# A gate's multiply later in VectorE's order, and seven buffers for stored keys and values

### Which function is being tuned?

```python
p = h @ w_in0                                   # q, k, v, gate z of both mixers, forget logits
s = (q @ k.T) * ATTN_SCALE + (Fq - Fk)          # fox: causal softmax with a forget bias
fo = softmax(where(causal, s, -inf)) @ v
z = (q @ k.T) * ATTN_SCALE                      # sb
after = cumsum(log_sigmoid(-z), reverse) - log_sigmoid(-z)
so = where(before, exp(log_sigmoid(z) + after), 0) @ v
mix = concatenate([fo * silu(fz), so * silu(sz)])
h = h + mix @ w_out0
u, v, z1 = split(rmsnorm(h) @ w_in1)
h = h + (u * (w_sp @ layernorm(v) + b_sp) * silu(z1)) @ w_out1
# also returned: the new keys and values of every head, logf, normalised v rows of the streams
```

### What does the change do?

A gate tile's multiply leaves dve_tile and becomes dve_gate. In VectorE's order it now stands behind the next tile of the plan (or ahead of the next gate, or ahead of a V step that is a stream step or ends a head's half, which reads gates). It counts on a semaphore of its own, s_gm, on which wait_bank, the next gate's first step on ScalarE and wait_gates now wait. From the 19th stored tile on, the copies to be stored go round seven buffers in place of three; the four new ones lie in the part of mixT that belongs to heads 6 and 7, which the last window alone writes, and there the multiply with gate number 42 first waits until their stores are through.

```diff
--- before.py
+++ after.py
@@ -196,7 +196,7 @@
 
 def on_dve(T):
     kind, g, a, i = TILE[T]
-    return kind in "KVQGSFXO" or (kind == "T" and i == 0)
+    return kind in "KVQSFXO" or (kind == "T" and i == 0)
 
 
 def on_act(T):
@@ -268,6 +268,9 @@
 assert all(SLAB_END[n_] < SLAB_END[n_ + 1] for n_ in range(31) if n_ % 4 != 3 and n_ > 2)
 GATE_TILE = [T_ for T_ in range(len(TILE)) if TILE[T_][0] == "G"]
 OUT_NO = {T_: n_ for n_, T_ in enumerate(OUT_TILES)}
+
+STG_BUF = [n_ % 3 if n_ < 18 else (n_ - 18) % 7 for n_ in range(len(OUT_TILES))]
+STG_USE = [STG_BUF[0:n_].count(STG_BUF[n_]) for n_ in range(len(OUT_TILES))]
 STREAM_DONE = [T_ for T_ in range(len(TILE)) if TILE[T_][0] == "S"]
 FROW_TILE = {(g_, a_, i_): T_ for T_, (k_, g_, a_, i_) in enumerate(TILE) if k_ == "F"}
 SUM_TOTAL = sum_
@@ -390,6 +393,7 @@
         Vg = [rC.take([128, 17, 256], BF16) for _ in range(2)]
         QT = [rC.take([128, 2, NOWN], BF16) for _ in range(2)]
         stg = [rC.take([128, 256], F32) for _ in range(3)]
+        stg += [mixT[:, 6:8, :].rearrange("p a b -> p (a b)")[:, 512 * k:512 * k + 512].bitcast(F32) for k in range(4)]
         gtmp = rC.take([128, 368], F32)
         Knb = [rC.take([128, 256], BF16) for _ in range(4)]
         Kc = rC.take([128, 8, 256], BF16)
@@ -682,7 +686,8 @@
         s_ed = sem("tile_kept_dve")
         s_ea = sem("tile_kept_act")
         s_gs = sem("gate_act_steps")
-        s_stg = [sem(f"stg{i}_stored") for i in range(3)]
+        s_gm = sem("gate_made")
+        s_stg = [sem(f"stg{i}_stored") for i in range(7)]
         s_kc = sem("cache_k_landed")
         s_vc = sem("cache_v_landed")
         s_z = sem("sb_scores_made")
@@ -707,6 +712,8 @@
         def wait_bank(pe, T):
 
             if T >= 3:
+                if TILE[T - 3][0] == "G":
+                    pe.wait_ge(s_gm, GATE_NO[T - 3] + 1)
                 if DVE_EV[T - 3]:
                     pe.wait_ge(s_ed, DVE_EV[T - 3])
                 if ACT_EV[T - 3]:
@@ -789,11 +796,6 @@
                 c0, c1 = QCH[i]
                 dve.tensor_scalar(out=QT[g % 2][:, hh, c0:c1], in0=bk[:, 0:c1 - c0], scalar1=SCALE, scalar2=None, op0=ALU.mult
                                   ).then_inc(s_ed, 1)
-            elif kind == "G":
-                c0, c1 = QCH[i]
-                dve.wait_ge(s_gs, 3 * GATE_NO[T] + 3)
-                dve.tensor_tensor(out=mixT[:, hg + hh, c0:c1], in0=bk[:, 0:c1 - c0], in1=gtmp[:, 0:c1 - c0], op=ALU.mult
-                                  ).then_inc(s_ed, 1)
             elif kind == "F":
                 k = fox_half(g, hh, i)
                 if k == 1:
@@ -807,9 +809,21 @@
                     wait_stream_done(dve, 4 * g + hh - 1)
                 dve.tensor_copy(out=KcT[:, 0, :], in_=bank_bf(T % 3)).then_inc(s_ed, 1)
 
+        def dve_gate(dve, T):
+
+            kind, g, hh, i = TILE[T]
+            c0, c1 = QCH[i]
+            hg = GROUPS[g][0] * 8 + GROUPS[g][1]
+            dve.wait_ge(s_gs, 3 * GATE_NO[T] + 3)
+            if g == 7 and GATE_NO[T] == 42:
+                for b in range(3, 7):
+                    dve.wait_ge(s_stg[b], 16 * STG_BUF.count(b))
+            dve.tensor_tensor(out=mixT[:, hg + hh, c0:c1], in0=banks[T % 3][:, 0:c1 - c0], in1=gtmp[:, 0:c1 - c0], op=ALU.mult
+                              ).then_inc(s_gm, 1)
+
         def wait_gates(dve, g, heads, chunks):
 
-            dve.wait_ge(s_ed, max(DVE_EV[GATE_OF[g, hh, c]] for hh in heads for c in chunks))
+            dve.wait_ge(s_gm, max(GATE_NO[GATE_OF[g, hh, c]] for hh in heads for c in chunks) + 1)
 
         def act_tile(act, T):
             kind, g, hh, i = TILE[T]
@@ -819,7 +833,7 @@
                 k = 3 * GATE_NO[T]
                 act.wait_ge(s_pt, T + 1)
                 if k:
-                    act.wait_ge(s_ed, DVE_EV[GATE_TILE[GATE_NO[T] - 1]])
+                    act.wait_ge(s_gm, GATE_NO[T])
                 act.activation(out=gtmp[:, 0:n], in_=bk[:, 0:n], func=AF.Exp, scale=-1.0).then_inc(s_gs, 1)
                 act.wait_ge(s_gs, k + 1)
                 act.activation(out=gtmp[:, 0:n], in_=gtmp[:, 0:n], func=AF.Ln, bias=1.0).then_inc(s_gs, 1)
@@ -835,9 +849,9 @@
                 rows = tile_rows(i)
                 act.wait_ge(s_pt, T + 1)
                 act.wait_ge(s_ed, DVE_EV[T])
-                if n >= 3:
-                    act.wait_ge(s_stg[n % 3], 16 * (n // 3))
-                act.activation(out=stg[n % 3][0:rows, :], in_=bk[0:rows, 0:256], func=AF.Copy).then_inc(s_ea, 1)
+                if STG_USE[n]:
+                    act.wait_ge(s_stg[STG_BUF[n]], 16 * STG_USE[n])
+                act.activation(out=stg[STG_BUF[n]][0:rows, :], in_=bk[0:rows, 0:256], func=AF.Copy).then_inc(s_ea, 1)
 
                 if g == 0:
                     act.wait_ge(s_ea, ACT_EV[T])
@@ -850,7 +864,7 @@
             m, h0 = GROUPS[g]
             name = out_names[m][kind == "V"]
             dst = okv[name][i * 128:(i + 1) * 128, :] if i < 8 else okv[name + "_s"]
-            eng.dma_start(out=dst[:, h0 * 128:h0 * 128 + 256], in_=stg[n % 3][0:rows, :]).then_inc(s_stg[n % 3], 16)
+            eng.dma_start(out=dst[:, h0 * 128:h0 * 128 + 256], in_=stg[STG_BUF[n]][0:rows, :]).then_inc(s_stg[STG_BUF[n]], 16)
 
         def sp_tile(sp, T):
             if T in OUT_NO and TILE[T][1]:
@@ -1311,11 +1325,26 @@
                 elif not sb:
                     act_values_fox(act, g, x)
 
+        def ends_or_stream(g, s):
+            kind, hh, base, pp = STEPS[GROUPS[g][0]][s]
+            return kind == "c" or pp == (0 if GROUPS[g][0] else 7 if base else 3)
+
         def dve_window(dve, g):
             sb = g >= 0 and g < NSB
+            gate = None
             for what, x in PLAN[g]:
+                is_gate = what == "tile" and TILE[x][0] == "G"
+                if gate is not None and (is_gate or (what == "V" and ends_or_stream(g, x))):
+                    dve_gate(dve, gate)
+                    gate = None
+                if is_gate:
+                    gate = x
+                    continue
                 if what == "tile":
                     dve_tile(dve, x)
+                    if gate is not None:
+                        dve_gate(dve, gate)
+                        gate = None
                 elif what == "N":
                     dve_norm0(dve, x)
                 elif what == "L":
@@ -2021,8 +2050,8 @@
         def _(sp):
             for g in range(-1, 8):
                 sp_window(sp, g)
-            for i in range(3):
-                sp.wait_ge(s_stg[i], 16 * 48)
+            for i in range(7):
+                sp.wait_ge(s_stg[i], 16 * STG_BUF.count(i))
             sp.wait_ge(s_lfo, 32)
             join(sp, 1)
             sp_out0(sp)
```

### Where does the old version spend its time?

The page is one execution under the profiler, slowest core; times in us unless marked ns, Lnnn a source line. Parts: engine busy times, 40 slices in busy tenths (PEclk is TensorE's granted clock), DMA queues, the critical chain, the costliest instruction groups (busy, mean ns, idle before and its releaser), DMA issues.

```text
span 2395.1 us, 49845 instructions; the slowest of 8 cores (2388.5 to 2395.1 us)
## 1 busy us (share of the span) xinstructions
PE 2297.9 (96%) x17578; PEld 1573.2 (66%) x17578; DVE 660.9 (28%) x1288; ACT 813.3 (34%) x2189; POOL 438.1 (18%) x603
## 2 busy tenths in 40 slices
PE   5899999999999999999879999999999999999998
PEld 4666767667676676767544488887666666665564
DVE  5631111111113444444443410004322211211114
ACT  3435455554654434343441144443000000001111
POOL 1022223322231011001010011114222333210000
PEclk9999999999999999999979999999999999999999
DMA  9734334443344443435677344444544655426453
GB/s 232 198 71 84 57 63 84 75 84 54 68 82 77 86 81 69 77 64 90 108 138 196 115 84 73 72 62 77 97 80 71 102 87 86 71 39 139 98 112 150
DMA packets 105001, 224.64 MB, mean 94 GB/s; under 512 B 16512, under 2 KB 41664, under 8 KB 99008
## 3 DMA queue, kind: packets, MB, share of 16 engines
q0 software_dynamic: 63936, 142.63, 37.4%
q1 hardware_dynamic: 37792, 76.43, 9.7%
q10 hardware_dynamic: 3040, 2.39, 0.3%
HBM read 327.28 MB, written 36.73 MB: 152 GB/s over the span
## 4 chain that ended last, share of the span: by engine, by line
PE 90%; DMA 3%; ACT 2%; issue 2%; DVE 1%; ACTq 0%; DVEq 0%; POOL 0%; POOLq 0%
PE bank L1708 20%; PE bank L751 14%; PE bank L758 14%; PE bank L1644 11%; PE bank L1926 10%; PE bank L1430 5%; PE bank L978 1%; PE bank L1096 1%; PE bank L1059 1%; PE bank L1066 1%; DMA arena<-w_in 1%; PE bank L1216 1%; PE bank L1218 1%; PE bank L1142 1%; DMA o_sv<-arena 1%
## 5 line engine op out<-in xcount | busy, mean ns | idle before, releaser
L1708 PE MATMUL bank<-arena 128*128 128x368 bf16 (+1 forms) x3072 | 477.6, 317 | 0.0
L758 PE MATMUL bank<-arena 128*128 128x256 bf16 (+3 forms) x3328 | 396.3, 276 | 24.0 <-ACT arena L840 13.7
L1708 PEld LDWEIGHTS bank<-arena 128*128 128x128 bf16 x3072 | 297.9, 98 | 169.4 <-issue 0.2
L758 PEld LDWEIGHTS bank<-arena 128*128 128x128 bf16 (+1 forms) x3328 | 327.0, 100 | 81.1 <-issue 32.9
L751 PE MATMUL bank<-arena 128*128 128x368 bf16 (+2 forms) x2048 | 371.4, 335 | 2.8 <-issue 1.2
L751 PEld LDWEIGHTS bank<-arena 128*128 128x128 bf16 x2048 | 197.4, 98 | 146.5 <-issue 12.1
L1644 PE MATMUL bank<-arena 128*128 128x256 bf16 (+1 forms) x2304 | 255.2, 273 | 1.5 <-DVE arena L1475 1.5
L1926 PE MATMUL bank<-arena 128*128 128x448 bf16 (+5 forms) x1440 | 250.5, 337 | 0.0
L1644 PEld LDWEIGHTS bank<-arena 128*128 128x128 bf16 (+1 forms) x2304 | 226.1, 99 | 30.3 <-issue 7.0
L1926 PEld LDWEIGHTS bank<-arena 128*128 128x128 bf16 (+1 forms) x1440 | 142.1, 99 | 108.2 <-issue 3.0
L440 POOL DMA_DIRECT2D arena<-w_in x192 | 104.2, 558 | 585.4 <-PE bank L1644 312.0
(11 more groups left out here) (181 smaller groups left out, 2299.3 us busy)
## 6 DMA issues: line engine op xcount, KB each, us to landing
arena<-w_in POOLq DMA_DIRECT2D x320, 256.0 KB, 8.0
arena<-xall SPq DMA_DIRECT2D x24, 1024.0 KB, 9.6
arena<-w_out POOLq DMA_DIRECT2D x12, 896.0 KB, 17.2
arena<-csk POOLq DMA_DIRECT2D x16, 512.0 KB, 5.3
arena<-csv POOLq DMA_DIRECT2D x16, 512.0 KB, 5.6
arena<-cfk POOLq DMA_DIRECT2D x16, 512.0 KB, 5.6
arena<-cfv POOLq DMA_DIRECT2D x16, 512.0 KB, 7.3
arena<-w_out POOLq DMA_DIRECT2D x8, 1024.0 KB, 11.6
```

Of the source, the lines that this page charges most:

```text
L758: ins = pe.matmul(out=bk[0:rows, 0:264 if n == 1 else 256], lhsT=hT[:, c, t0:t0 + rows], rhs=w[:, c, :], start=(c == 0), stop=(c == 15))
L1708: ins = pe.matmul(out=o, lhsT=slab[:, k, wc], rhs=h1T[:, k, t0:t1], start=(k == 0), stop=(k == 15))
```

### What were the times without the change?

| what | value |
|---|---|
| time, median of 3 | 2413.62 us |
| the profiled execution's own time | 2396.69 us |
| its span, slowest core | 2395.1 us |
| granted clock of TensorE, mean, all cores | 0.986 to 0.988 |
| TensorE busy | 2297.9 us (96%) |
| ScalarE, VectorE busy | 813.3 us (34%), 660.9 us (28%) |
| gate multiplies (L795) | 48, from 149.2 to 1194.9 us |
| VectorE idle before them, until ScalarE's third step (L827) | 191.4 us |
| TensorE waited for ScalarE's copy to stg (L840), whole run | 13.7 us at L758, 1.1 us at L751 |
| the same from 150 to 740 us | 1.8 us at L758, 1.1 us at L751 |

### What did the forecast say?

The prediction took TensorE to bound the kernel and summed 3 us (subtraction), 1 us (multiply) and 1 us (buffers) to 5 us, 0.2%. From executions of 2396.7 to 2413.6 us less 5 us, it forecast 2404 us, between 2387 and 2424 us.

### What happened to the run time?

The kernel now needs 0.65% less time.

The changed kernel takes 2388.46 us, before 2400.11 us in the runs beside it (medians of 21 runs each). The ratio is 0.9935, 95% interval 0.9906 to 0.9964: faster by 9 to 23 us, 12 us by the medians. Some executions of every kernel run slower, with part of the chip at a lower granted clock; the ratios leave them out, the medians do not.

A forecast was written before the change was run, and what follows sets the result against it.

The forecast's parts named there:

- TensorE is the bound, and only its waits can be won back: Whole kernel: TensorE busy 2297.9 of 2395.1 us, matmuls left alone; only its waits for VectorE or ScalarE, about 150-1248 us, winnable.
- The subtraction's waits give 3 us: Forgetting windows: of 9.1 and 5.4 us that TensorE lost to the softmax subtraction (L1164), 3 us come back.
- 1 us of the 1.6 at the multiply comes back: Forgetting windows: TensorE lost 1.6 us at L723 to the gate's multiply itself; 1 us of it was counted as won.
- the gate's bank about 10 us: At gates: the bank comes free one tile later, but TensorE needs it three tiles on, about 10 us, nearly all slack.
- About half of the subtraction's waits lie in the last window: Last attention window: about half of the 9.1 and 5.4 us lost to the subtraction, most of it behind the gates.
- Seven buffers give 1 us: Stored-tile copies after 150 us: at most the 2.9 us TensorE lost to ScalarE's copies can be won; 1 us counted.
- The strongest way to slower: All 48 gates: the held 0.53 us multiply lands before TensorE's next bank, 25 us in all, kernel 2439 us.

### Why the prediction's gain was too small

The prediction was a gain of 5 us. The time that it named, 2404 us with a range of 2387 to 2424 us, holds the measured 2388.46 us, but near its lower end and by the width of the range: it allowed for the spread of the kernel before, 2396.7 to 2413.6 us, whose median over 21 runs was then 2400.11 us. The gain, 12 us by the medians, 12.9 us by the traces and 15.6 us by the ratio 0.9935, is two to three times the forecast.

**TensorE is the bound, and only its waits can be won back.** The first half held, the second is the step that failed: it put the length of the matmuls at no change. TensorE was busy for 2290.5 us against 2297.9 us, with the same 17578 matmuls. From the first gate to the output projection, as means of the 8 cores, it was idle for 3.3 us less and busy for 9.5 us less. In the last attention window of core 0 its idle time fell by 3.5 us (20.5 to 17.0) and its busy time by 6.0 us (67.0 to 61.0).
The main cause of the measured gain is this: with the multiply behind the next tile, the softmax subtraction no longer waits for the gate's three ScalarE steps, so TensorE idles less and its clock stays up longer. Two measurements carry it. In the otherwise changed kernel with the multiply in its old place, the last window took 83.8 us, against 77.8 us with it held, and the stretches ahead 1012.2 against 1010.0 us; that is 8.2 of the 12.9 us, 3.3 us of it idle time and 4.9 us busy time. And in the kernel before, with VectorE still standing behind each gate and only 208 matmuls that nobody reads put into TensorE's waits, the window went from 87.0 to 78.4 us and the kernel to 0.9969 of its time, interval 0.9957 to 0.998. The other 4.7 us are there with the multiply still in its old place.

The Trainium skill, in "TensorE: Matmul & The Clock Gate", section "HAM oscillation — how this bites in real kernels", tells of a matmul kernel that waits 3 to 5 us for a DMA behind each tile and whose clock falls at every one of these waits, so that the cost of warming up is paid again each time. The trace agrees in part. The granted clock of the last window was 0.90 in its first 35 us and 0.74 in the rest before, and 1.00 and 0.80 after, but here falls stood behind waits of 0.97 and 1.60 us, and not behind each: with the multiply in its old place and its own semaphore the clock stayed at 1.00 behind one of 1.25 us.

**The subtraction's waits give 3 us, and 1 us of the 1.6 at the multiply comes back.** The waits for the subtraction fell by more than that, from 14.5 us (9.1 and 5.4) to 6.7 us between 740 us and the end of the attention windows. Other waits ate most of it. Those for the held multiply rose from 1.6 to 7.5 us, 5.4 us of them ahead of the last window, where the prediction counted on a fall by 1 us. Up to the last window the sum did not shrink: 11.0 us before, 11.2 us after. The prediction gave the gate's bank about 10 us until TensorE needs it; where the transposes of cached keys are the third tile after a gate, TensorE was ready for it 2.3 us after the gate's last matmul. What these windows did give is again the clock: with the gates held there and not in the last window, all stretches ahead of it took 1010.0 us, against 1012.2 us with none held.

**About half of the subtraction's waits lie in the last window.** It was 9.3 of the 14.5 us. But the window's share of the gain is larger than its waits: 9.2 of the 12.9 us that the attention windows became shorter (87.0 to 77.8 us, and 1013.7 to 1010.0 us ahead of it). It has little to fill with but the tiles of its own six gates, and its granted clock was the lowest of the kernel, 0.83 from 1145 to 1250 us. The page of before showed it as the one 7 among nines in its row of the clock, and the prediction left it out:

```profile
PEclk9999999999999999999979999999999999999999
```

**Seven buffers give 1 us.** They give nothing: with three buffers put back the last window took 78.5 us against 77.8 us, the stretches ahead 1010.0 us in both, and TensorE's waits for the copies were the same within 0.1 us. What the buffers took away, 19.0 us of ScalarE's waits for stores, was not what TensorE waited for. Its own waits for the copies after 150 us rose with the change, from 2.9 to 4.6 us.

**The semaphore of its own.** The prediction had no term for it. Put alone into the kernel before, it brought 5 us by the medians, 2395.77 against 2400.93 us, ratio 0.9983, interval 0.9971 to 0.9994, with nearly the same waits and a shorter time at low clock: 84.4 us in the last window against 87.0. As that kernel has three buffers, it is not the buffers; how the semaphore shifts the clock stays open.

**The strongest way to slower**, the multiply landing in front of TensorE's next bank at every gate for 25 us, came true in a small part: 3.8 us more wait in the forgetting windows ahead of the last, and 2.1 us in the last.

### What carries over to other kernels?

A wait of the matmul engine can cost more than its length, as here, where 3.3 us less of idle time came with 9.5 us less of busy time. Before pricing one, read the granted clock of its stretch: where it is below 1.0, count the busy time beside the idle time, and compare the length of the same tile at either level. Where a stage has too little work to fill its waits, matmuls that nobody reads, written to a bank that the next tile overwrites, are a cheap test of how much of it is the clock. When a result is held back to let others pass, look for the tile that needs its buffer next.

### What did the runs show of the hardware that I had not expected?

- Filling six waits of 1.6 to 3.5 us with 208 matmuls that do nothing made an 87 us stage 8.6 us shorter; its granted clock on core 0 went from 0.83 to 0.96 from 1145 to 1250 us.
- The granted clock fell also in a stage in which TensorE is 97% busy: in the kernel before, on core 0, behind a wait of 0.97 us, it was 0.67 from 1085 to 1090 us, and 16 matmuls of 512 columns took 5.31 us in place of 3.61 us. Whether such a wait brings a fall differs from core to core: with the multiply in its old place, but on its own semaphore, core 0 kept its clock behind a wait of 1.25 us there, and cores 1 and 6 did not.
- That a fall comes in a stretch at all is a property of the program more than of chance. The stretch between the first gates of the second and the third window took 150.4 us, as a mean of the cores, in the kernel before (149.6 to 151.4 us) and 150.5 us in it with the matmuls in the waits (149.6 to 151.6 us), where 4 of 8 cores had a fall near 350 us. It took 149.4 us in all six kernels in which the gates' multiplies count on their own semaphore (149.3 to 149.5 us), and none of their 48 cores had one. Why is not shown.
